# Two-layer mixer and expert network: the sample tokens computed in the dense passes, and fewer gathered rows multiplied on TensorE

## What was changed

- The 32 samples join the dense passes: `TD` is 288 instead of 256, and the gathered tokens are 256 instead of 288. Block 4 has no rows any more, so a layer gathers 512 rows instead of 576.
- The one-hot stage has 72 groups instead of 64. Each has one `v` row of block 0 with its diagonal on TensorE and one `u` row on VectorE, instead of two and one. The other 56 `v` rows of block 0 are added by VectorE in the V pass.
- The one-hot products are written into PSUM interleaved (four tokens next to each other), and VectorE multiplies them into `WB` in runs of four elements, instead of one element every `TD`.
- `x` is stored to DRAM before the gathers, its space holds four of the six row buffers, and it is loaded again during the last output chunk. The last 24 rows of a layer, but for the two that go to the other buffers, wait until the first of that chunk's `v` tiles have been used, as their buffers lie in `WB`. ScalarE copies seven of the eight dense output chunks out of PSUM until `x` is back.
- The samples' index, weight and output steps of their own go; their routes are transposed by VectorE into the dense tokens' routes. Queries for the dense tokens are scaled in another order.

The core of the diff:

```diff
-TD = 2 * P
-TG = T - TD
-C_ROW = NK * TD
+TG = 2 * P
+TD = T - TG
+C_UO = 32768
 NBUF = 6
-C_DOT = C_ROW + 4 * DM
-C_DG = C_DOT + TG
-NAR = C_DG + 2 * P
+C_DOT = NK * TD
+C_IX = C_DOT + TG
+NAR = C_SQ + 4 * T
 BLOCKS = (0, 2, 3, 1, 4)
-PCOL = (TD, TD + P, 0, P, 2 * TD)
+PCOL = (TD, TD + P, 0, P, TG)
 GCOL = {0: 0, 1: P, 4: 2 * P, 2: 288, 3: 288 + P}
 C_SC = 36 * T
-C_IN2 = 89 * TD
-C_SVI = 106 * TD
+C_IN2 = 89 * TG
+C_SVI = 106 * TG
 C_CD = C_SVI + 2176
 C_TK = C_CD + 2048
 N_U1, N_U2, N_U3 = 54, 54, 20
 U_FIRST, U_AT_OUT = 18, N_U1 + 24
 U_OPEN = -(-N_U3 // RING) * RING + RING
 assert N_U1 % 3 == N_U2 % 3 == 0 and N_U1 + N_U2 + N_U3 == NK and C_SC + 3 * DM <= C_IN2 and C_IN2 + 3 * DM <= C_SVI
-assert C_SQ + 4 * T <= NAR and C_TK + 11 * P <= NK * TD
+assert C_IX + TG <= NAR and C_TK + 11 * P <= C_UO and C_UO + 3 * DM <= NK * TD
...
-    u = {b: [("u", b, k) for k in range(n)] for b, n in ((0, P), (1, P), (4, TSA))}
-    v = {b: [("v", b, k) for k in range(n)] for b, n in ((0, P), (1, P), (4, TSA))}
+    u = {b: [("u", b, k) for k in range(P)] for b in range(2)}
+    v = {b: [("v", b, k) for k in range(P)] for b in range(2)}
     order = u[0] + u[1][:N_EARLY]
-    rest = u[1][N_EARLY:]
-    for g in range(64):
-        order += v[0][2 * g:2 * g + 2]
-        order.append(rest.pop(0))
-    return order + u[4] + rest + v[4] + v[1]
-
-
-N_EARLY = 40
+    for g in range(N_OH):
+        order += [v[0][g], u[1][N_EARLY + g]]
+    return order + u[1][N_EARLY + N_OH:] + v[0][N_OH:] + v[1]
+
+
+N_EARLY = 32
+N_OH = TD // 4
 ROWS = row_order()
 NROW = len(ROWS)
-on_tensor = lambda n: ROWS[n][0] == "v" and ROWS[n][1] == 0
+N_SW = (NROW - 24) // NBUF * NBUF
+on_tensor = lambda n: ROWS[n][0] == "v" and ROWS[n][1] == 0 and ROWS[n][2] < N_OH
...
-    ROW = [hflat[:, DC * TD + DM * i:DC * TD + DM * (i + 1)] for i in range(2)] + [AR[:, C_ROW + DM * i:C_ROW + DM * (i + 1)] for i in range(4)]
-    DG = [AR[:, C_DG + P * i:C_DG + P * (i + 1)] for i in range(2)]
+    xflat = xT[:, :, :].rearrange("p c t -> p (c t)")
+    ROW_G = [hflat[:, DC * TD + DM * i:DC * TD + DM * (i + 1)] for i in range(2)]
+    ROW_X = ROW_G + [xflat[:, DM * i:DM * (i + 1)] for i in range(4)]
+    ROW_W = ROW_G + [AR[:, DM * i:DM * (i + 1)] for i in range(4)]
+    row_buf = lambda n: (ROW_X if n < N_SW else ROW_W)[n % NBUF]
+    DG = [hflat[:, 2048 + P * i:2048 + P * (i + 1)] for i in range(2)]
+    YD = [hflat[:, TD * c:TD * (c + 1)] for c in range(DC - 1)]
+    xkept = nc.dram_tensor("x_kept", [P, DC * T], F32, kind="Internal").ap()
...
+            g.wait_ge(h_r.sem, h_r.at(l, 26))
+            g.nop(nofuse=True)
+            g.dma_start(xkept, xflat).then_inc(xk_st.sem, 16)
...
+            g.wait_ge(xk_st.sem, xk_st.at(l, 16))
+            g.nop(nofuse=True)
             for n, (table, blk, k) in enumerate(ROWS):
-                if blk != 0 and table == "u" and known < (2 if blk == 1 else 3):
-                    known = 2 if blk == 1 else 3
-                    g.wait_ge(ix_r.sem, ix_r.at(l, known))
-                    g.nop(nofuse=True)
-                elif n == 0:
-                    known = 1
-                    g.wait_ge(ix_r.sem, ix_r.at(l, 1))
+                if table == "u" and k == 0:
+                    g.wait_ge(ix_r.sem, ix_r.at(l, blk + 1))
                     g.nop(nofuse=True)
                 if n >= NBUF:
                     used = row_t if on_tensor(n - NBUF) else row_v
                     g.wait_ge(used.sem, used.at(l, RANK[n - NBUF]))
                     g.nop(nofuse=True)
-                g.indirect_dma_start(ROW[n % NBUF], None, TABLE[table],
+                if n == N_SW + 2:
+                    g.wait_ge(ring_used[RING - 1], tiles_used(l, G_W + G_U + G_V - 4))
+                    g.nop(nofuse=True)
+                if n == N_SW + NBUF:
+                    g.dma_start(xflat, xkept).then_inc(xr_ld.sem, 16)
+                g.indirect_dma_start(row_buf(n), None, TABLE[table],
                                      bass.IndirectOffsetOnAxis(ap=IDX[:, GCOL[blk] + k:GCOL[blk] + k + 1], axis=0)).then_inc(row_ld[n % NBUF].sem, 16)
...
             for c in range(DC):
                 for blk in (0, 1):
-                    token_major(blk, 0, P, hG[:, c, blk * P:(blk + 1) * P], c)
-                for q in range(4):
-                    i = token_major(4, q, TSA, hG[:, c, 2 * P:TG], c)
+                    i = token_major(blk, hG[:, c, blk * P:(blk + 1) * P], c)
...
-            for g in range(64):
+            for g in range(N_OH):
                 b = g % 2
                 pe.wait_ge(oi_v.sem, oi_v.at(l, g + 1))
                 pe.nop(nofuse=True)
...
                     pe.wait_ge(w_ev.sem, w_ev.at(l, g - 1))
                     pe.nop(nofuse=True)
                 for j in range(4):
-                    i = mm(PS[:, 2 + b, j * P:(j + 1) * P], OHJ[b][:, j, :], OHI[b][:, j, :], start=True, stop=True)
+                    i = mm(PS[:, 2 + b, :].rearrange("p (i t) -> p t i", t=4)[:, j, :], OHJ[b][:, j, :], OHI[b][:, j, :], start=True, stop=True)
                 i.then_inc(oh_mm.sem, 1)
-                for r in (2 * g, 2 * g + 1):
-                    n = T_ROWS[r]
-                    pe.wait_ge(row_ld[n % NBUF].sem, row_ld[n % NBUF].at(l, 16 * (n // NBUF + 1)))
-                    pe.nop(nofuse=True)
-                    pe.wait_ge(dg_s.sem, dg_s.at(l, r + 1))
-                    pe.nop(nofuse=True)
-                    for hf in range(2):
-                        i = mm(HTK[0][:, hf, :], DG[r % 2], ROW[n % NBUF][:, hf * 512:(hf + 1) * 512], start=(r == 0), stop=(r == P - 1))
-                    i.then_inc(row_t.sem, 1)
-            pe.wait_ge(w_ev.sem, w_ev.at(l, 64))
+                n = T_ROWS[g]
+                pe.wait_ge(row_ld[n % NBUF].sem, row_ld[n % NBUF].at(l, 16 * (n // NBUF + 1)))
+                pe.nop(nofuse=True)
+                pe.wait_ge(dg_s.sem, dg_s.at(l, g + 1))
+                pe.nop(nofuse=True)
+                for hf in range(2):
+                    i = mm(HTK[0][:, hf, :], DG[b], row_buf(n)[:, hf * 512:(hf + 1) * 512], start=(g == 0), stop=(g == N_OH - 1))
+                i.then_inc(row_t.sem, 1)
...
-            out_chunk(0, 0)
-            out_chunk(0, 1)
-            turned(0, 0)
-            with pe.Fori(1, 3) as d:
+            with pe.Fori(0, 2) as d:
                 for b in range(2):
                     out_chunk(d, b)
+            out_chunk(2, 0)
+            turned(0, 0)
+            out_chunk(2, 1)
             out_chunk(3, 0)
-            turned(1, 4)
             out_chunk(3, 1)
-            turned(2, 1)
+            turned(1, 1)
...
+                    if blk == 0 and k == N_OH:
+                        v.wait_ge(row_t.sem, row_t.at(l, N_OH))
+                        v.nop(nofuse=True)
...
+            for j, src in enumerate((DIJ[4][:, 0:TSA], DIJ[4][:, TSA:2 * TSA], GW[:, GCOL[4]:GCOL[4] + TSA])):
+                NV.transpose(ROd[:, j, TG:TD], src)
...
-            for g in range(64):
-                if g + 1 < 64:
+            for g in range(N_OH):
+                if g + 1 < N_OH:
                     onehots(g + 1)
                 v.wait_ge(oh_mm.sem, oh_mm.at(l, g + 1))
                 v.nop(nofuse=True)
-                z = WBt[:, 4 * g:4 * g + 4, :]
-                tt(z, z, PS[:, 2 + g % 2, :].rearrange("p (t i) -> p t i", t=4), ALU.mult).then_inc(w_ev.sem, 1)
+                z = WB[:, :, 4 * g:4 * g + 4]
+                tt(z, z, PS[:, 2 + g % 2, :].rearrange("p (i t) -> p i t", t=4), ALU.mult).then_inc(w_ev.sem, 1)
                 row()
...
-            start, samples = at, RANK[ROWS.index(("v", 4, TSA - 1))]
-            for c in range(DC):
-                if start + 24 * c < samples <= start + 24 * (c + 1):
-                    rows(samples)
-                    v.drain().then_inc(ya_v.sem, 1)
-                rows(start + 24 * (c + 1))
-                dense_out(c)
-                if c == 2:
-                    gathered_out(0)
-            gathered_out(4)
+                for c in range(DC):
+                    z = xT[:, c, blk * P:(blk + 1) * P]
+                    stt(z, HTK[blk][:, c // 4, (c % 4) * P:(c % 4 + 1) * P], MOD[:, 40 + c, 0:1], z, ALU.mult, ALU.add)
+
+            rows(RANK[N_SW + NBUF + 5])
+            v.wait_ge(xr_ld.sem, xr_ld.at(l, 16))
+            v.nop(nofuse=True)
+            for c in range(DC - 1):
+                v.wait_ge(yd_v.sem, yd_v.at(l, c + 1))
+                v.nop(nofuse=True)
+                residual(c, 40 + c, (TG, TD), YD[c])
+                v.drain()
+                row()
+            gathered_out(0)
             rows(len(V_ROWS))
             v.drain().then_inc(ya_v.sem, 1)
+            v.wait_ge(ring_used[RING - 1], tiles_used(l, G_W + G_U + G_V - 1))
+            v.nop(nofuse=True)
+            residual(DC - 1, 40 + DC - 1, (TG, TD), PS[:, 3, 0:TD])
+            v.drain().then_inc(yd_v.sem, 1)
             gathered_out(1)
...
+            activated(1)
+
+            def dense_kept(c):
```

(139 more changed lines are left out.)

11 lines of the change are left out of this document (3 added, 8 removed).

## What the kernel has to compute

```python
def _peer(x, w_q, keys, u_tab, v_tab):          # u_tab, v_tab: 16384 experts x 1024
    def run(xb):
        q = (xb @ w_q).reshape(blk, PEER_HEADS, 2, PEER_QDIM // 2)
        s = jnp.einsum("thpd,pnd->thpn", q, keys)
        sv, si = lax.top_k(s, PEER_TOPK)
        cand = sv[:, :, 0, :, None] + sv[:, :, 1, None, :]
        cidx = si[:, :, 0, :, None] * N_KEYS + si[:, :, 1, None, :]
        best, pos = lax.top_k(cand.reshape(...), PEER_TOPK)
        eidx = jnp.take_along_axis(cidx.reshape(...), pos, axis=-1)
        g = jax.nn.softmax(best, axis=-1)
        act = jax.nn.gelu(jnp.einsum("thkd,td->thk", u_tab[eidx], xb))
        return jnp.einsum("thk,thkd->td", g * act, v_tab[eidx])
```

## Baseline

| | before |
|---|---|
| timed, median of three | 5398.28 us |
| profiled execution | 5393.54 us, span 5392.0 us |
| TensorE busy | 4978.9 us (92%), granted clock 0.959 |
| VectorE busy | 2965.5 us (55%) |
| U pass matmuls, both layers (L1283, 128x256, 4096) | 888.4 us, 11.0 idle before them |
| V pass matmuls, both layers (L1326, 128x256, 4096) | 889.7 us, 0.0 idle before them |
| one-hot stage of layer 2 | from about 4592 to 4886 us |
| TensorE, VectorE, ScalarE busy in 4600 to 4880 us | 269.95, 210.67, 162.87 of 280 us; clock 1.00 |
| DMA in 4600 to 4880 us | 0.95 busy, 339 GB/s |
| DMA in 4886 to 5340 us (V pass of layer 2) | 0.94 busy, 371 GB/s |
| VectorE one-hots in 4600 to 4880 us (L2088, x240) | 359 ns each, four to a group |

### Profiler output for the unedited kernel

How to read it: one execution, slowest core, us unless ns; L and a number is a source line. 1 busy time by engine, 2 the same in 40 slices (tenths; PEclk the granted TensorE clock), 3 DMA queues, 4 the chain that set the end, 5 groups by cost and what they waited for, 6 DMA issues and landing times.

```text
span 5392.0 us, 85871 instructions
## 1 busy us (share of the span) xinstructions
PE 4978.9 (92%) x26412; PEld 3975.3 (74%) x26412; DVE 2965.5 (55%) x5777; ACT 971.9 (18%) x2138; POOL 1977.2 (37%) x2729
## 2 busy tenths in 40 slices
PE   7999899799999989999789998997999999999996
PEld 5887776577888855788668877764778888557885
DVE  2643333335889677655536433332358896776555
ACT  1112112110121155100011121121111212551000
POOL 4430001324654456534344200013256444565343
PEclk9999999789999999999889999998999999999997
DMA  7653789566899999999877437896678999999997
GB/s 278 237 172 118 220 253 301 180 220 225 285 351 362 420 336 340 371 377 378 331 262 242 155 121 218 262 294 197 206 257 284 351 372 417 326 339 387 369 387 278
DMA packets 741320, 1547.36 MB, mean 287 GB/s; under 512 B 66576, under 2 KB 407568, under 8 KB 739936
## 3 DMA queue, kind: packets, MB, share of 16 engines
q0 software_dynamic: 267744, 916.38, 46.1%
q1 hardware_dynamic: 473216, 626.61, 34.2%
HBM read 1378.65 MB, written 298.29 MB: 311 GB/s over the span
## 4 chain that ended last, share of the span: by engine, by line
PE 61%; DMA 11%; DVE 9%; issue 8%; DVEq 4%; SPq 4%; POOL 2%; POOLq 1%; ACT 0%; ACTq 0%
PE PS L1326 16%; PE PS L674 9%; PE PS L778 7%; PE PS L1314 7%; PE PS L1212 3%; DMA arena<-u_rows,RO 3%; DMA hT<-u_rows,RO 3%; PE PS L905 2%; PE PS L1236 2%; PE PS L1231 2%; DMA u_rows<-arena 2%; DVE arena L1936 2%; PE PS L1305 2%; DVE PS L1942 1%; PE PS L817 1%
## 5 line engine op out<-in xcount | busy, mean ns | idle before, releaser
L1283 PE MATMUL PS<-hT,ring 128*128 128x256 f32 x4096 | 888.4, 380 | 11.0 <-DMA ring<-in_uv 10.9
L1326 PE MATMUL PS<-arena,ring 128*128 128x256 f32 x4096 | 889.7, 380 | 0.0
L1283 PEld LDWEIGHTS PS<-hT,ring 128*128 128x128 f32 x4096 | 780.3, 191 | 118.6 <-issue 12.1
L1326 PEld LDWEIGHTS PS<-arena,ring 128*128 128x128 f32 x4096 | 781.2, 191 | 107.7 <-issue 1.0
L1936 DVE CUSTOM_DVE_ANT_0 arena<-arena,PS 128x1024 f32<-128x1024 f32 x424 | 513.1, 1218 | 233.6 <-DMA arena<-u_rows,RO 211.5
L549 POOL DMA_DIRECT2D u_rows<-arena x1024 | 565.3, 554 | 141.8 <-DVE arena L1483 60.6
L778 PE MATMUL PS<-hT,ring 128*128 128x272 f32 x2304 | 599.5, 406 | 4.0 <-DMA ring<-in_wst 3.9
L653 POOL DMA_INDIRECT arena<-u_rows,RO x424 | 415.0, 979 | 380.1 <-DVE arena L1936 256.6
L778 PEld LDWEIGHTS PS<-hT,ring 128*128 128x128 f32 x2304 | 435.4, 196 | 95.7 <-issue 14.4
L674 PE MATMUL PS<-hT,ring 128*128 128x272 f32 x2048 | 478.1, 393 | 0.0
L674 PEld LDWEIGHTS PS<-hT,ring 128*128 128x128 f32 x2048 | 385.4, 190 | 77.6 <-issue 0.9
(11 more groups left out here) (389 smaller groups left out, 6409.9 us busy)
## 6 DMA issues: line engine op xcount, KB each, us to landing
ring<-in_uv SPq DMA_DIRECT2D x512, 512.0 KB
ring<-in_wst SPq DMA_DIRECT2D x312, 512.0 KB
u_rows<-arena POOLq DMA_DIRECT2D x1024, 128.0 KB, 4.6
v_rows<-in_uv SPq DMA_DIRECT2D x256, 512.0 KB, 6.4
arena<-in_uv POOLq DMA_DIRECT2D x216, 512.0 KB, 6.1
arena<-in_ck SPq DMA_DIRECT2D x128, 256.0 KB, 5.4
arena<-in_cvv POOLq DMA_DIRECT2D x64, 256.0 KB, 4.0
hT<-in_cvv POOLq DMA_DIRECT2D x64, 256.0 KB, 5.6
```

The lines of the kernel that those rows point to most:

```text
L1283: i = mm(PS[:, 2 + s % 2, 0:TD], ring[:, s, c, :], hD[:, c, :], start=(c == 0), stop=(c == DC - 1))
L1326: i = mm(PS[:, 2 + b, 0:TD], ring[:, s, j, :], WB[:, row, :], start=(row == 0), stop=(row == NK - 1))
```

## On the chip

Change in run time: -0.4%.

The changed kernel takes 5375.62 us (median of ten, 5361.49 to 5393.63) against 5399.6 us (median of ten) for the kernel before: ratio 0.996, 95% interval 0.9948 to 0.9972. It is faster by 0.4%, a small gain but clear of the noise, where a slower kernel was forecast. The profiled execution took 5361.49 us, its span is 5359.9 us, against 5392.0 us before; it was the fastest of the ten, so the profiles differ by 32 us where the medians differ by 24.

A forecast was written before the change was run, and what follows sets the result against it. TensorE was taken to bound the expert network; 115 - 48 - 17 - 15 = 35 us a layer, less perhaps 5 to 10 at the U pass's end, made about 55 us slower in all: 5450 us, range 5385 to 5505.

The forecast's parts named there:

- The one-hot stage: Expert network: groups fall to 3.3 us, 72 of them 238 us plus 7 to start, against some 293; returns 48 us a layer.
- The dense columns: U and V passes: 288 columns take 245 ns a matmul against 217, 28 ns x 4096 = 115 us more a layer.
- The term that set the 3.3 us: VectorE's work in a one-hot group: one-hots 1.44 us, row 1.3, product 0.8 with runs of four; 3.2 to 3.5 us.
- The 339 GB/s of the stage before: One-hot stage: a group's two gathers of 0.52 MB need 3.1 us at this rate.
- the removed row: One-hot stage: two rows of four matmuls at 463 ns took 3.7 us a group; with one, TensorE needs 2.9 us.
- The end of the layer: After the V pass: TensorE waited 36 us a layer; held rows land some 15 us after the pass, 15 us back.
- An easier end of the U pass: End of the U pass: may return 5 to 10 us a layer.
- The samples' own transposes: At the end of the expert network: their removal returns 10 us a layer.
- Their token-major products: The samples' token-major products: their removal returns about 7 us a layer.
- The other side: Groups at TensorE's 2.9 us, held rows ending with the V pass: 30 and 20 us more a layer, about 5360; faster 0.16.

## Looking back

### Why the forecast of a slower kernel was wrong

**The main cause of the outcome.** The change pays 107 us a layer for 32 more columns in the dense passes. It gets 82 us back in the one-hot stage (299 to 217 us), some 20 at the end of the layer, some 9 at the end of the U pass, 10 in the V pass, where the samples' own transposes are gone, and about 6 between the first query and the U pass. In the profiles that is 18 to 20 us a layer in favour of the change, and 0.4% in the timed runs. The largest gain comes from taking 56 of the 128 `v` rows of block 0 out of the stage: with them put back alone, the stage took 311 us instead of 217, the V pass stayed at 497 us, and the kernel took 5561.87 us instead of 5375.62. With two rows a group both their gathers (4.6 us) and their matmuls (4.4 us) were a limit, and the V pass has room for the moved rows.

**The dense columns: right, a little too dear.** The forecast was 28 ns a matmul and 115 us a layer; measured were 26.1 ns and 107 us. With the two passes at 256 columns alone the changed kernel took 5172.11 us. TensorE has no idle time in the V pass before or after the change, so this term could be read from busy time over count.

**The one-hot stage: here the forecast failed.** It put a group at 3.3 us and the stage at 245, a gain of 48 us a layer. The group takes 3.0 us and the gain is 82 us. Of the 34 us between, 21 are the group's 0.3 us; 7 were added for the start of the stage, which the 3.0 us contain; and 6 lie in the stage before, taken as 293 us where it is 299, from the first one-hot matmul at 4586.7 us to the V pass. The 34 us a layer, 68 in all, turn the forecast of 55 us slower into one of 13 us faster; the dense columns make up another 16.

The term that set the 3.3 us was VectorE's, put at 3.2 to 3.5 us. Its terms, and those beside it, were too large:

- VectorE's four one-hots were counted as 4 x 359 ns = 1.44 us. The mean ns of one counts the overlap with its neighbours; in the timeline the four take 1.11 us together, in the kernel before as in the changed one. The row, the one-hots and the product together took 3.48 us before, so that a product of 0.68 instead of 1.30 us leaves 2.9 us, and VectorE was busy for 2.8 us a group.
- TensorE was put at 2.9 us and was busy for 183.14 of 198 us, 2.8 us a group.
- The product was put at 0.8 us and took 677 ns, against 1303 ns before. With the products not interleaved the stage took 234 us and the kernel 33 us more than the changed one, by the ratios; VectorE was then busy for 227 of 230 us. The Trainium skill, "Vector Engine (DVE) Microarchitecture Reference", section 5.2, says that a port runs at full rate only on runs of two or more adjacent 4-byte words that start on an 8-byte boundary. It gives 1.054 ns per element for such runs, 1.71 to 1.98 ns for hops of 4 KB at every element and 2.50 to 2.51 ns for steps of 24 words. The trace agrees that runs are the faster form: 1303 / 512 = 2.54 ns before, with steps of 1 KB in `WB`, and 677 / 512 = 1.32 ns after, both with the fixed cost and the overlap in them.
- The 339 GB/s of the stage before were taken as its rate for two gathers, 3.1 us. Inside the stage the changed kernel moves 354 GB/s with the DMA engines busy for 97%, and two rows of 0.524 MB take 3.0 us. That is its group, and what TensorE (92% busy) and VectorE (94%) wait for in it is mostly rows, so the gathers stand closest to the limit now; no run took them away alone to show it. The Trainium skill, "DMA: Bandwidth & Descriptors", section "Measured (HBM→SBUF, 128 partitions, SWDGE, issued from GpSimd)", has 341 GB/s for transfers of 1 MB; the stage, with several half as large in flight, moves a little more.

**What a row costs in the stage.** The forecast charged the removed row with its matmuls, 4 x 463 ns. That was only half of the reason. Measured from the changed kernel with two rows a group, whose stage takes 311 us: when the second row was still gathered and its matmuls were cut to four columns of 512, the stage shrank by 3 us and TensorE waited 117 us for rows. When it was not gathered and the other row was multiplied twice, the stage shrank by 18. With both gone it shrank by 94. Gathers and matmuls had each been a limit, at 4.6 and 4.4 us a group, and only a change that took both away could gain much.

**Where the rows went.** TensorE is busy without a pause through the 497 us of the V pass, and for 120 us of them the DMA engines ran at 158 GB/s and VectorE had 8.9 us of work. With the 56 rows left in the one-hot stage, VectorE's longest pause in the V pass of layer 2 is 219 us; with them moved it is 112 us. The forecast took this absorption for granted, and it held.

**The end of the layer: the size nearly right, the mechanism not.** The forecast said that the last rows, held back until the last output chunk, would still end about 15 us after the V pass, and counted 15 us back. TensorE's wait is 16.4 us a layer, where it was 36, so 20 came back. With 18 rows held back instead of 24 the wait was 9.0 us and the kernel took 5354.75 us. But the forecast reasoned from bytes. In layer 2 of the changed kernel the rows set the pace only at first: VectorE waits 7.6 us for one that was issued behind the load of `x`, and 0.3 to 1.2 us for each of the next five. The last of these waits is the first line here:

```profile
5310.29 1.29 DVE L1946 SCALAR_TENSOR_TENSOR PS<-arena,PS 128x1024 f32<-128x1024 f32 x1 [0.44 <-DMA arena<-v_rows,arena]
...
5331.46 5.46 DVE L1946 SCALAR_TENSOR_TENSOR PS<-arena,PS 128x1024 f32<-128x1024 f32 x4
5337.03 2.68 DVE L1946 SCALAR_TENSOR_TENSOR PS<-hT,arena,PS 128x1024 f32<-128x1024 f32 x2
```

From there to the last row, 29 us later, VectorE works on the held rows, 1.29 us each, and on `x` without waiting for a transfer. So the size agreed partly by luck, as the transfers that it was reckoned from did not set the end.

**The smaller terms.** An easier end of the U pass was counted at about 7.5 us a layer; the wait for the first one-hots fell by 9 us. The samples' own transposes were counted at 10 us and the V pass gave back 10. Their token-major products were counted at 7 us; TensorE turned the tokens in 4.2 us less in layer 1 and in the same time in layer 2, where the granted clock was 0.61.

**The other side was named, with the wrong chance.** A faster kernel was said to need groups at 2.9 us and held rows that end with the V pass, and to take about 5360 us. The first came nearly true: the stage took 217 us, the 2.9 us of a group and the 7 of the start together. It alone would not have given a clear gain by the forecast's own sum, 55 us less 2 x 28; the stage before being 6 us longer, the cheaper columns and the 5 us more at the end of each layer did the rest. The second did not come true, as the held rows ended 16 us after the pass.

### What to carry to other kernels

Cost a stage that several engines share by each engine's own sum, and take that sum from the timeline or from busy time, never from count times the mean of one. Where two limits coincide, relieving one shows little: ask of a moved piece of work what it took from every engine and from the DMA queues, and look for a stage whose limit is another engine. A rate that a stage once moved need not be the most that it can move: 339 GB/s at 95% busy became 354 at 97%.

### What the runs showed of the hardware

- One-hot matmuls that write PSUM at every fourth float32 element took 277 ns, against 275 ns with adjacent elements before and 285 ns in the changed kernel with its products not interleaved; a group's eight took 1.05 us before and after the change. The Trainium skill, "PSUM — Partial Sum Buffer", section "Specifications (TRN2)", says that a pattern that is not contiguous slows matmuls significantly; for these float32 matmuls of 128 columns the measurement shows no such cost.
- Gathers of 128 rows of 4 KB into six buffers moved 339 to 354 GB/s with the DMA engines 95 to 97% busy, while ring tiles, gathers and the load of `x` together moved 387 GB/s at 98%.
- The mean ns of one VectorE instruction in a stream overstates its cost: four one-hots of 359 ns took 1.11 us together.
